# Scaling the first block's activations once, so that ScalarE can read gate products straight from PSUM

## The edit

The factor per token is multiplied into XG once, on VectorE, while the token jobs run. As each of the last four token jobs finishes with its two slices of XH and XL, those slices are made anew from the scaled XG: the high part on ScalarE, the low part on VectorE. From unit 16 on the products come out of TensorE already normed. The four convolution inputs are then copied out of PSUM without a factor; the eight gated tiles and the 24 gate tiles are no longer drained by VectorE: ScalarE reads them from PSUM, applies sigmoid or gelu, and its semaphore frees the bank. In the diff, two hunks that only renumber a wait are left out.

```diff
 
 DR_A = 0
 DR_B = DR_A + 16
-DR_C = DR_B + 12
-DR_D = DR_C + 48
+DR_C = DR_B + 4
+DR_D = DR_C + 24
 DR_E = DR_D + KD
 DR_F = DR_E + 2 * NF
 DR_G = DR_F + KD
...
                     act.wait_ge(qk_red, 4 * j + t)
                 act.activation(TG1[:], QK[:, j, t, :], ACT.Square).then_inc(qk_sq, 1)
 
+            def x_scaled_high(u):
+                act.wait_ge(unit_done, U_B - 4 + u + 1)
+                for k in (2 * u, 2 * u + 1):
+                    act.wait_ge(xg_done, TT + k + 1)
+                    act.activation(XH[:, k, :], XG[:, k, :], ACT.Copy).then_inc(xh_tok, 1)
+
             for n in range(U_A, U_B):
+                if n == U_B - 1:
+                    x_scaled_high(3)
                 hi(n + 4)
+                if U_B - 4 <= n < U_B - 1:
+                    x_scaled_high(n - U_B + 4)
                 j, t = divmod(n - 4, 4)
                 if 4 <= n < 8:
                     qk_square(0, t)
...
 
             for i in range(12):
                 hi(U_B + i + 4)
+                if i in (2, 3, 6, 7, 8, 9, 10, 11):
+                    act.wait_ge(unit_done, U_B + i + 1)
+                    if i >= 6:
+                        act.wait_ge(tg_used, (6, 7, 8, 9, 10, 11).index(i) + 1)
+                    act.activation((TG0, TG1)[i % 2][:], PS[:, i % 2, :],
+                                   ACT.Sigmoid if i < 8 else ACT.Gelu_apprx_tanh).then_inc(tg_act, 1)
                 if i == 0:
                     qkt_scaled(1)
                 stick_act(i)
-                if i in (2, 3, 6, 7, 8, 9, 10, 11):
-                    act.wait_ge(drained, DR_B + i + 1)
-                    t = (TG0, TG1)[i % 2]
-                    act.activation(t[:], t[:], ACT.Sigmoid if i < 8 else ACT.Gelu_apprx_tanh)\
-                       .then_inc(tg_act, 1)
 
             for b in range(2):
                 if b == 0:
...
                     for r in range(6):
                         n = U_C + 12 * b + 6 * q + r
                         hi(n + 4)
+                        if r < 4:
+                            act.wait_ge(unit_done, n + 1)
+                            if b or q:
+                                act.wait_ge(drained, DR_C + 8 * b + 4 * q - 4 + r + 1)
+                            bank = r % 2 if b == 0 and q == 0 else r
+                            act.activation(GS[:, r, :], PS[:, bank, :], ACT.Sigmoid,
+                                           bias=col(V_BG + BRANCHES[b] * KD + 4 * q + r))\
+                               .then_inc(gs_ready, 1)
                         if b == 0 and q == 0 and r < 4:
                             stick_act(12 + r)
                         if q == 0 and r == (1, 0)[b]:
...
                             else:
                                 act.wait_ge(sc_scan, 12)
                             act.activation(BH[:], src[:], ACT.Copy).then_inc(bh_ready, 1)
-                        if r < 4:
-                            act.wait_ge(drained, DR_C + 16 * b + 8 * q + r + 1)
-                            act.activation(GS[:, r, :], GS[:, r, :], ACT.Sigmoid,
-                                           bias=col(V_BG + BRANCHES[b] * KD + 4 * q + r))\
-                               .then_inc(gs_ready, 1)
 
             for p in range(10):
                 hi(U_C + 24 + p + 4)
...
                     act.wait_ge(c_ready, KW)
                     act.activation(BH[:], CACC[:], ACT.Copy).then_inc(bh_ready, 1)
                 if p < 8:
-                    act.wait_ge(drained, DR_C + 32 + p + 1)
+                    act.wait_ge(unit_done, U_C + 24 + p + 1)
+                    if p < 4:
+                        act.wait_ge(drained, DR_C + 12 + p + 1)
+                    else:
+                        act.wait_ge(av_done, 4)
                     gs = (GS, GSB)[p // 4]
-                    act.activation(gs[:, p % 4, :], gs[:, p % 4, :], ACT.Sigmoid,
+                    act.activation(gs[:, p % 4, :], PS[:, p % 4, :], ACT.Sigmoid,
                                    bias=col(V_BG + BRANCHES[2] * KD + p)).then_inc(gs_ready, 1)
                 if p == 2:
 
...
                     dve.wait_ge(qk_ready, 4 * i + tt + 1)
                     dve.transpose(QK[:, i, tt, :], QK[:, i, tt, :]).then_inc(qk_turned, 1)
 
+            def x_scaled(ks):
+                for k in ks:
+                    dve.tensor_tensor(XG[:, k, :], XG[:, k, :], RBC[:], ALU.mult).then_inc(xg_done, 1)
+
+            def x_scaled_low(u):
+                for k in (2 * u, 2 * u + 1):
+                    dve.wait_ge(xh_tok, TT + k + 1)
+                    dve.tensor_tensor(XL[:, k, :], XG[:, k, :], XH[:, k, :].bitcast(F32), ALU.subtract)\
+                       .then_inc(xl_tok, 1)
+
             for n in range(U_A, U_B + 4):
                 j, t = divmod(n - 4, 4)
-                if n < U_B:
+                if n < U_B - 1:
                     lo(n + 4)
                 if n == 2:
                     dve.wait_ge(vec_t, 1)
...
                 if n == 6:
                     dve.wait_ge(rb_done, 1)
                     dve.tensor_copy(RBC[:], PS[:, 0, :]).then_inc(rb_ready, 1)
+                    dve.wait_ge(rb_ready, 1)
+                    dve.wait_ge(xl_tok, TT)
+                    x_scaled(range(4))
+                if n == 7:
+                    x_scaled(range(4, KD))
                 if n >= 4 and t == 0:
                     dve.wait_ge(unit_done, U_A + 4 * j + 4)
                 if 4 <= n < 8:
...
                     var = SMALL[:, S_LN + 24:S_LN + 32].rearrange("p (t two) -> p t two", two=2)[:, :, 1]
                     dve.tensor_scalar(SMALL[:, S_LN + 40:S_LN + 44], var, EPS, None, ALU.add)\
                        .then_inc(vg_var, 1)
+                if U_B - 4 <= n < U_B:
+                    x_scaled_low(n - U_B + 4)
+                if n == U_B - 1:
+                    lo(n + 4)
             def gate_norm(tt):
                 sd = SMALL[:, S_LN + 40:S_LN + 44]
                 if tt == 0:
...
                 if i in tg_jobs:
                     k = tg_order.index(i)
                     dve.wait_ge(tg_act, k + 1)
+                    if i < 8:
+                        dve.wait_ge(drained, DR_B + k + 1)
                     dve.tensor_tensor(tg_jobs[i], tg_jobs[i], (TG0, TG1)[i % 2][:], ALU.mult)\
                        .then_inc(tg_used, 1)
 
...
                 dve.wait_ge(unit_done, U_B + i + 1)
                 if i in (0, 1, 4, 5):
                     c = i % 4 + (2 if i >= 4 else 0)
-                    dst = CPAD[:, c, 32:]
-                else:
-                    dst = (TG0, TG1)[i % 2][:]
-                    if i >= 6:
-                        dve.wait_ge(tg_used, tg_order.index(i) - 1)
-                dve.tensor_tensor(dst, PS[:, i % 2, :], RBC[:], ALU.mult).then_inc(drained, 1)
+                    dve.tensor_copy(CPAD[:, c, 32:], PS[:, i % 2, :]).then_inc(drained, 1)
                 if i == 0:
                     gate_norm(1)
                 if i == 1:
...
                     for r in range(6):
                         n = U_C + 12 * b + 6 * q + r
                         dve.wait_ge(unit_done, n + 1)
-                        if r < 4:
-                            if b or q:
-                                dve.wait_ge(drained, DR_C + 16 * b + 8 * q - 4 + r + 1)
-                            bank = r % 2 if b == 0 and q == 0 else r
-                            dve.tensor_tensor(GS[:, r, :], PS[:, bank, :], RBC[:], ALU.mult)\
-                               .then_inc(drained, 1)
                         if b == 0 and q == 0 and r == 0:
                             pair_mask(11)
                         lo(n + 4)
...
             for p in range(10):
                 if p < 9:
                     dve.wait_ge(unit_done, U_C + 24 + p + 1)
-                if p < 8:
-                    if p < 4:
-                        dve.wait_ge(drained, DR_C + 28 + p + 1)
-                    else:
-                        dve.wait_ge(av_done, 4)
-                        dve.wait_ge(at_ready, 16)
-                    dve.tensor_tensor((GS, GSB)[p // 4][:, p % 4, :], PS[:, p % 4, :], RBC[:], ALU.mult)\
-                       .then_inc(drained, 1)
                 if p < 9:
                     lo(U_C + 24 + p + 4)
                 if p == 0:
...
                 if 3 <= i < 15:
                     pair_turn(i - 3)
 
+            def x_scaled_parts(k):
+                pe.wait_ge(xh_tok, TT + k + 1)
+                pe.wait_ge(xl_tok, TT + k + 1)
+
             for i in range(12):
-                pe.wait_ge(drained, DR_B + i - 1 if i >= 2 else DR_A + 8 + i + 1)
-                cm_unit(U_B + i, i % 2, XH, XL)
+                if i in (0, 1):
+                    pe.wait_ge(drained, DR_A + 8 + i + 1)
+                elif i in (2, 3, 6, 7):
+                    pe.wait_ge(drained, DR_B + (2, 3, 6, 7).index(i) + 1)
+                else:
+                    pe.wait_ge(tg_act, (4, 5, 8, 9, 10, 11).index(i) + 1)
```

(23 more changed lines are left out.)

## The computation

```python
h = rms_norm(x, ln1_g)                 # x * rsqrt(mean(x*x) + eps) * g, per token
z_a, z_b, z_c, z_g = split(h @ w_in)   # 1024, 1024, 1536, 3072 columns
u, v = split(gelu(z_a))
y_a = (u * chunked_spatial_gating(layer_norm(v))) @ w_a_out
p, g_lin = split(z_b)
c = p * sigmoid(g_lin)                 # then a causal convolution of 31 taps
y_b = silu(layer_norm(conv(c))) @ w_b_out
y_c = stick_breaking_attention(q, k, vv) @ w_c_out     # q, k, vv from z_c
gates = sigmoid(z_g + b_gate)          # three gates of 1024 columns
x = x + (gates[0]*y_a + gates[1]*y_b + gates[2]*y_c) @ w_out
```

## Where the time went without the edit

| what | before |
|---|---|
| median of 3 runs | 1281.52 us (1281.34 to 1283.18) |
| the profiled execution: its time, its span | 1281.51 us, 1279.8 us |
| TensorE multiplications busy | 1265.8 us, 99% |
| VectorE busy | 872.5 us, 68% |
| ScalarE busy | 584.7 us, 46% |
| VectorE busy in tenths, the first ten slices of 32 us | 6 4 8 9 8 9 9 8 9 9 |
| granted TensorE clock, mean | 0.999 |
| longest waits of TensorE for another engine | 3.3 us (3 times) and 1.7 us, both in the second block; 1.6 us at the start |

### One profiled run, no edit

One profiled execution on the slowest core, in us unless ns is written; L12 is line 12 of the kernel. 1 busy time (PEld: TensorE's weight loads), 2 busy tenths in 40 slices (PEclk: granted clock), 3 DMA queues, 4 the chain that ended last, 5 costly groups with the idle time before them and its releaser, 6 DMA issues.

```text
span 1279.8 us, 15383 instructions
## 1 busy us (share of the span) xinstructions
PE 1265.8 (99%) x5767; PEld 1018.3 (80%) x5767; DVE 872.5 (68%) x1162; ACT 584.7 (46%) x859; POOL 87.3 (7%) x68
## 2 busy tenths in 40 slices
PE   9999999999999999999999999999999999999998
PEld 7888777888888888888888888888877767777886
DVE  6489899899868766666665334675379998654544
ACT  6235466232364443333343223513378888644223
POOL 0000222000000200000000001200012220000000
PEclk9999999999999999999999999999999999999999
DMA  8556222432322333333222222359724455755421
GB/s 284 155 132 171 66 66 67 164 99 85 113 83 83 99 99 99 98 98 98 98 98 99 98 98 67 100 137 220 218 75 125 136 140 141 203 138 148 164 66 66
DMA packets 220906, 153.36 MB, mean 120 GB/s; under 512 B 119688, under 2 KB 196400, under 8 KB 220592
## 3 DMA queue, kind: packets, MB, share of 16 engines
q1 hardware_dynamic: 220832, 152.58, 40.5%
q10 hardware_dynamic: 16, 0.00, 0.0%
HBM read 134.21 MB, written 18.35 MB: 119 GB/s over the span
## 4 chain that ended last, share of the span: by engine, by line
PE 88%; DVE 5%; ACT 3%; issue 2%; DMA 0%; SPq 0%; ACTq 0%
PE PS L1883 87%; ACT WH L708 1%; PE PS L1950 1%; DVE WL L1148 1%; DVE TB L1730 1%; DVE SMALL L1711 1%; ACT S2A L987 0%; DMA STAGE<-in_w_in 0%; ACT S2B L987 0%; DVE YR L1761 0%; DVE SMALL L1716 0%; DVE S2B L1706 0%; ACT UC L1035 0%; ACT L1039 0%; DVE S2A L1706 0%
## 5 line engine op out<-in xcount | busy, mean ns | idle before, releaser
L708 ACT ACTIVATE WH<-STAGE 128x1024 fp32r<-128x1024 f32 x214 | 225.7, 1057 | 532.4 <-PE PS L1883 516.7
L1148 DVE TENSOR_TENSOR WL<-STAGE,WH 128x1024 fp32r<-128x1024 f32 x214 | 277.5, 1299 | 167.6 <-ACT WH L708 167.1
L1883 PE MATMUL PS<-XH,WH 128*128 128x512 f32 x960 | 380.6, 396 | 1.7 <-DVE GS L1802 1.7
L1883 PE MATMUL PS<-XH,WL 128*128 128x512 f32 x960 | 373.9, 389 | 0.0
L1883 PE MATMUL PS<-XL,WH 128*128 128x512 f32 x960 | 373.7, 389 | 0.0
L1883 PEld LDWEIGHTS PS<-XH,WH 128*128 128x128 f32 x960 | 180.2, 188 | 45.0 <-issue 4.9
L1883 PEld LDWEIGHTS PS<-XL,WH 128*128 128x128 f32 x960 | 180.3, 188 | 38.7 <-issue 2.4
L1883 PEld LDWEIGHTS PS<-XH,WL 128*128 128x128 f32 x960 | 180.2, 188 | 38.0
L1883 PE MATMUL PS<-WH,XH 128*128 128x512 f32 x224 | 88.0, 393 | 0.3
L1883 PE MATMUL PS<-WH,XL 128*128 128x512 f32 x224 | 87.2, 389 | 0.0
L1883 PE MATMUL PS<-WL,XH 128*128 128x512 f32 x224 | 87.2, 389 | 0.0
(11 more groups left out here) (290 smaller groups left out, 1783.4 us busy)
## 6 DMA issues: line engine op xcount, KB each, us to landing
STAGE<-in_w_in SPq DMA_DIRECT2D x52, 1024.0 KB, 5.1
STAGE<-in_w_up SPq DMA_DIRECT2D x22, 1024.0 KB, 5.1
STAGE<-in_w_down SPq DMA_DIRECT2D x11, 1024.0 KB, 5.0
probabilities<-TB SPq DMA_DIRECT2D x48, 128.0 KB, 5.8
PT<-probabilities SPq DMA_DIRECT2D x18, 256.0 KB, 5.6
STAGE<-in_w_out SPq DMA_DIRECT2D x4, 1024.0 KB, 5.1
STAGE<-in_w_rnn_out SPq DMA_DIRECT2D x4, 1024.0 KB, 5.3
STAGE<-in_w_attn_out SPq DMA_DIRECT2D x4, 1024.0 KB, 5.3
```

What stands on the lines that cost most here:

```text
L708: act.activation(ring(WH, n), staged(n), ACT.Copy).then_inc(hi_done, 1)
L1148: dve.tensor_tensor(ring(WL, n), staged(n), ring(WH, n).bitcast(F32), ALU.subtract)\
L1883: return pe.matmul(out_, lhsT, rhs, start=start, stop=stop, skip_group_check=True)
```

## Measured

New time over old: 1.0027, so close to no change.

The kernel became slower: 1284.89 us (median of 12 runs, 1284.49 to 1287.29) against 1281.53 us (12 runs beside it). The ratio is 1.0027, 95% interval 1.0019 to 1.0036, which is 3.4 us. In every kernel here, that of before too, some executions took about 1.5 us longer than the rest, a few still longer, so medians of few runs are blurred.

What follows compares the result with a forecast made beforehand. The prediction took TensorE to bound the kernel where the change acts. The sum on its chain was 0 us, so 1281.5 us stays; it predicted 1282 us, range 1279 to 1287 us.

Steps and rivals of the forecast that it cites:

- the likeliest case: Whole kernel: time within 0.2% of before, chance 0.63.
- the sum, 0 us on TensorE's path: Chain of waits: removed drains lie off it and TensorE's instruction count stays the same, so 1281.5 us stays.
- A bank freed sooner therefore finds nobody waiting: Gate stage: TensorE is already 100% busy, so taking 21.8 us of drains off VectorE gains nothing.
- The price of the added work: VectorE: 8 scalings and 8 low parts, estimated at 16 x 0.69 = 11 us.
- The hand-over: Behind token unit 15: parts 6 and 7 need about 1.2 us copies, 1.4 us subtractions; 4 us available unless VectorE is behind.
- A second stop: Behind unit 15: 5.5 us of low parts precede the first drain freeing a bank for the third unit.
- The way to the slower side: Hand-over: VectorE's backlog stops TensorE once, at worst 5.5 us, ending at 1287 us; over 0.2% slower had chance 0.25.

## Looking back

### Why the prediction was right in the stage and wrong at its entrance

The forecast was 1282 us, within 0.2% as the likeliest case, from 1279 to 1287 us. The time was 1284.89 us against 1281.53, a ratio of 1.0027 (1.0019 to 1.0036). It lies in the range, but the sum, 0 us on TensorE's path, was wrong by 3.4 us. That the range held is partly luck: it had been drawn for a backlog of VectorE at one place, and half of the loss came from another that the forecast did not look at.

- **The main cause.** The work that makes the scaled activations, eight multiplications (the scalings) and eight subtractions (the low parts) of 0.69 us each on VectorE, stands in VectorE's fixed order ahead of work that TensorE waits for. With the eight scalings moved behind the token drains of the same iterations, by which VectorE empties PSUM banks that TensorE writes next, the kernel took 1283.12 us; with the new low parts left out as well, 1281.50 us, the time of before (1281.49). So the place of the scalings costs 1.8 us and the low parts 1.6 us, and that is all of it. For the scalings the order alone is shown to be the cause; the low parts were left out and not moved, so whether another place would spare their 1.6 us is not shown.
- **"A bank freed sooner therefore finds nobody waiting": right.** The forecast held that taking the drains off VectorE gains nothing. TensorE was the chain's only engine from 29.4 to 640 us before the change. With the 32 drains through ScalarE alone, and the scaling and the new split left out, the kernel took 1282.0 us, no faster than before. The 21.8 us that VectorE no longer spends on drains were spent while TensorE was busy, and so were worth nothing.
- **The price of the added work: right in size.** The forecast was 16 x 0.69 us; the scalings took 688 ns and the low parts 684 ns each. The step that failed is the sum drawn from it: the scalings were counted as load, and nobody asked which instruction they stand in front of. Four of them, 2.49 us, sit ahead of the drain that frees the fourth PSUM bank of the first token job. Before the change that drain had about 0.8 us to spare (it ended at 60.64 us, and the multiplication that needs its bank came at 61.48). It ended at 63.05 us instead, and TensorE stood still for 1.94 us, with the restart about 2.1.
- **The hand-over: the right place, in part the wrong victim.** This is the point behind the last token job where TensorE first reads the scaled slices. The forecast held that the last two of the eight slices fit, 2.6 us of copies and subtractions against 4 us, if VectorE was not behind. It was behind: statistics of the gating norm ran up to 106.3 us, and the last low parts came only after them, so that TensorE started on the seventh slice 0.24 us late, and about 0.4 us with the slower restart. A second stop was feared for the bank of the third unit behind the hand-over; it came at the spatial gating, which waits for the normed VSG tiles of VectorE: its multiplications started 0.76 us later behind the attention scores than before.
- **The way to the slower side: right in kind.** The forecast's strongest case against itself was that VectorE's backlog of low parts stops TensorE once, by 5.5 us at the worst, for a time of 1287 us. VectorE had idle moments that absorbed most of it (1.65 and 2.00 us ahead of two weight subtractions between 91 and 103 us before the change), and the low parts cost 1.6 us of the 5.1 us that they take (1283.12 against 1281.50 us). The chance of 0.25 for over 0.2% slower rested on busy tenths over 32 us, where 0.8 us ahead of one drain decided. The larger stop even fell into the slice, 32 to 64 us, in which VectorE had been busy only 4 tenths, the idlest of the first ten.

### What to carry to other kernels

Here 21.8 us of work taken off an engine that the chain of waits didn't pass through were worth nothing, while eight multiplications put on the same engine cost 1.8 us, because four of them, 2.5 us, stood ahead of an instruction that the bounding engine waits for and that had 0.8 us of slack. So look up, for each place where work is added, the next instruction that frees a bank or feeds the bounding engine, and its distance to the moment when it is wanted, and put the addition behind it. An average of busy time did not show that distance: the costliest place lay in a slice that was 4 tenths busy.

### What the runs showed of the hardware

- ScalarE read PSUM more cheaply than SBUF here. Before the change it read the gate tiles from SBUF (busy us, mean ns, idle before; the rows after stand in the section on the result):

```profile
L865 ACT ACTIVATE GS<-GS,VEC 128x512 f32<-128x512 f32 x16 | 11.6, 722 | 17.7 <-DVE GS L1427 17.7
L841 ACT ACTIVATE TG<-TG 128x512 f32<-128x512 f32 x8 | 5.1, 641 | 0.0
```

  The sixteen sigmoids of the first two gates took 722 ns from SBUF and 670 ns from PSUM, the eight gated tiles 641 and 589 ns, 52 ns less in both. The eight sigmoids of the third gate took 716 and 721 ns before and 671 and 678 ns after, 45 and 43 ns less. The Trainium skill, Perfetto Trace Analysis, section Optimizing Scalar/DVE Operations, gives about 93 ns of overhead on SBUF and 51 ns on PSUM for ScalarE, 42 ns apart; the direction agrees, and the 43 to 52 ns measured decide.
- On VectorE, dropping the factor from a drain saved nothing: a plain copy of 128x512 from PSUM took 688 ns after, the multiplication by RBC 687 ns before, both into CPAD.
- TensorE's clock can fall behind a short stop, and need not. In the profiles of all six kernels TensorE stops for 1.70 to 1.73 us at the merge of the second block. In that of the kernel with the drains through ScalarE alone, the stretch right behind that stop ran partly at the lower level; the windows (us, busy, granted clock, DMA share, GB/s) around it:

```profile
1079.00:1082.00 3.00, 1.28 (x5) 0.86 0.00 0
1082.00:1085.00 3.00, 3.00 (x9) 0.57 0.55 182
1085.00:1088.00 3.00, 3.00 (x15) 1.00 1.10 314
```

  The granted clock of 0.57 is mostly the level of 1.2 GHz instead of 2.4. Multiplications started 0.43 us apart at the lower level and 0.23 us apart behind it, 9 in 3 us instead of 15, and the stretch cost about 1.6 us. With the scalings moved and the low parts left out, the middle window behind the same stop showed no fall:

```profile
1082.00:1085.00 3.00, 3.00 (x15) 1.00 0.71 224
```
